# Sixteen modulation units of the qkv stage: from VectorE multiply-adds to TensorE in four column groups

## Chip, cores, metric

The kernel runs on one core of a Trainium2 chip. The metric is the device time of one execution in microseconds (us). The median of three runs of the kernel before is 2239.14 us, from 2237.79 to 2240.81.

## What is computed

One encoder block on 1024 tokens of width 1024: an adaLN modulation of the input, one wide input projection that feeds dilated window attention and an RG-LRU, a merge and output projection, then sixteen routed SwiGLU experts. Of this the change touches the modulation vector and the place in the program at which it is computed:

```python
c_act = jax.nn.silu(c)                       # c: (1, 1024)
mod = c_act @ w_ada[l] + b_ada[l]            # w_ada: (1024, 6144)
shift1, scale1, gate1, shift2, scale2, gate2 = jnp.split(mod, 6, axis=-1)
h = modulate(rms_norm(x, norm1_w[l]), shift1, scale1)
...
proj = h @ w_in
q, k, v, xr, yr, g_attn, g_lru = jnp.split(proj, IN_SPLITS, axis=-1)
q = apply_rope(rms_norm(q.reshape(b, s, N_ATTN_HEADS, HEAD_DIM), q_norm_w), positions)
```

## The kernel before

The product `c_act @ w_ada` is cut into 24 "ada units" of 256 columns, 1 MB of weights each. Units 0 to 7 (shift1, scale1) belong to the first stage, `stage_norm`. Units 8 to 23 are needed only after the mixer, and `stage_qkv` computes them beside its own work. A unit is a [128 partitions, 8 chunks, 256] tile. `ada_unit` (L331) has VectorE multiply chunk 0 by its column of `silu_c` and add the other seven (L339, L341) into `acc`, 128 x 256. `ada_sum` (L348) has TensorE add up the 128 partitions: two matmuls with a half of `acc` as weights and a column of ones as the moving side (L352), into two columns of `ps_mod`. `acc` has two halves, used in turn.

`stage_qkv` (L513) has three parts on TensorE:

- the **qk loop**: twelve projections of 128 output columns by 1024 tokens (`b.project`, L298, 48 matmuls of 512 columns each: every fp32 product is three fp32r products of high and low parts). In pass j TensorE does project(j+1), `head_sums(j)` (L715: two matmuls with 32 weight columns, each in a column group of its own) and `ada_sum(8 + j)`. ScalarE squares and scales projection j (L590, L591), splits off the high part of the weights of item j+2 (L276) and issues four small DMAs that swap halves for the rotation. VectorE runs `rotate(j-1)` (L658 to L661), `ada_unit(8 + j)`, and the low part of item j+2 (L285).
- the **v0 part** (L739 to L755): nine token tiles against 256 columns of V (L747, 216 matmuls), then `ada_sum(20)`. It needs the low parts of both v items. `spread_one` (L735) and `normalise` (L684) apply the head norms beside it.
- the **vv part** (L756 to L783): 32 steps of six matmuls against the other 512 columns of V (L771), one spread in each of the first 21; `ada_sum` 21, 22 and 23 stand in steps 5, 13 and 29.

Each engine runs its list in order, and waits only on semaphores. Weights of every kind go through one ring of three slots of 1 MB in `tiles`, fetched by SyncE in the order of `fetch_plan` (L115); a slot is fetched again when the unit three places before has been read (`ada_read`) or split (`split_ready`). `pair_done` tells ScalarE that TensorE is through with a split pair.

TensorE waits in `ada_sum` for `ada_read`, which VectorE sends at the end of `ada_unit`:

```python
pe.wait_ge(b.ada_read, u + 1)
for i in range(2):
    last = b.nc.tensor.matmul(ps_mod[:, 2 * u + i:2 * u + i + 1], acc[:, u % 2, i * P:(i + 1) * P],
                              ones_col, start=True, stop=True)
```

Of the kernel before, what the change touches and what calls it, by code (L numbers as in the profile page):

```python
# [15 lines left out]
P = 128  # L16
# [10 lines left out]
KC = D // P  # L27
# [4 lines left out]
ROWS = 32  # L32
# [8 lines left out]
UNIT = 256  # L41
# [15 lines left out]
C_ID = 0  # L57
C_ONE = C_ID + P
C_EPS = C_ONE + 1
C_SEL = C_EPS + 1  # L60
C_SIGN = C_SEL + 2 * ROWS - 2
C_M0 = C_SIGN + 1
C_M1 = C_M0 + WINDOW
# [16 lines left out]
def constants():  # L80

    c = np.zeros((P, C_END), np.float32)
    p = np.arange(P)
    c[:, C_ID:C_ID + P] = np.eye(P)
    c[:, C_ONE] = 1.0

    c[:, C_SEL + ROWS - 2:C_SEL + ROWS] = (p[:, None] // HD == np.arange(2)[None, :]) / HD
    half = HD // 2
    c[:, C_SIGN] = np.where(p % HD < half, -1.0, 1.0)
    far = NEG  # L90
    y = np.arange(WINDOW)
    c[:, C_M0:C_M1] = np.where(np.abs(y[None] - HD - p[:, None]) <= 64, 0.0, far)

    rank = lambda u: 2 * p + u
    keys = np.concatenate([rank(0), rank(1)])
    for u in range(2):
        c[:, C_M1 + u * WINDOW:C_M1 + (u + 1) * WINDOW] = np.where(np.abs(keys[None] - rank(u)[:, None]) <= 64, 0.0, far)
    c[:, C_M2:C_TO0] = np.where(p[None] % 2 == p[:, None] % 2, 0.0, far)


    meet = p[:, None] % 16 == p[None] // 8
    c[:, C_TO0:C_TO12] = meet
    c[:, C_TO12:C_ROW12] = meet.T
    c[:, C_ROW12:C_ROW0] = p[:, None] // 16 == np.arange(TT)[None]
    tile = np.arange(TT)[None]
    c[:, C_ROW0:C_FREQ] = (p[:, None] % 4 == tile // 2) & (p[:, None] // 4 % 2 == tile % 2)
    inv = np.float32(10000.0) ** (-np.arange(half, dtype=np.float32) / np.float32(half))
    c[:, C_FREQ] = inv[p % half]
    c[:, C_EPS] = EPS
    c[:, C_PI2] = np.pi / 2  # L110
    return c


def fetch_plan():

    plan = [("ada", u, "dve") for u in range(8)]
    ada = lambda u: ("ada", u, "dve")
    plan += [("qk", 0, "dve"), ada(8)]
    for n in range(1, 6):
        plan += [("qk", n, "dve"), ada(7 + 2 * n), ada(8 + 2 * n)]  # L120
    plan += [("v", 0, "dve"), ada(19), ada(20), ada(21), ("vv", 0, "dve"), ("vv", 1, "dve"), ada(22), ada(23)]
    plan += [("xy", n, "dve") for n in range(KC)]
    plan += [("ga", 0, "dve")] + [("lru", n, "dve") for n in range(8)] + [("gl", 0, "dve"), ("attn", 0, "pe")]
    for n in range(1, 4):
        plan += [("ga", n, "dve"), ("gl", n, "dve"), ("attn", n, "pe")]
    plan += [("out", n, "dve") for n in range(4)]
    return plan
# [220 lines left out]
def ada_sum(b, pe, u, acc, acc_free, ps_mod, ones_col):  # L348
# [5 lines that stand above are left out]
    last.then_inc(acc_free, 1)  # L354
# [158 lines left out]
def stage_qkv(b, g):  # L513
# [3 lines left out]
    nc, d = b.nc, b.dram  # L517
    n_qk = 2 * QK_CHUNKS
# [4 lines left out]

    vv_steps = [(r, m, t) for r in range(2) for m in ((0, 1, 2, 3) if r == 0 else (2, 3, 4, 5)) for t in range(4)]
    vv_last = (3, 5)
    with ExitStack() as ctx:
        pos_in, folded, trig = b.sem("pos_in"), b.sem("folded"), b.sem("trig")
        sq_ready, sum_done, swap_in = b.sem("sq_ready"), b.sem("head_sums"), b.sem("swap_in")
        rot_read, rotated = b.sem("rot_read"), b.sem("qk_rotated")
# [17 lines left out]
        ps_r = b.ps("ps_spread", [P, HALF], ctx)  # L547
        ps_mod = b.ps("ps_mod1", [P, HALF], ctx)
        const, par_a, mod, cact, acc = g.const, g.par_a, g.mod, g.cact, g.acc
        proj_out = lambda j: ps_a[:, 2 * (j % 2):2 * (j % 2) + 2, :].rearrange("p a n -> p (a n)")  # L550
        spread = [ps_r[:, :], ps_s[:, 0, :], ps_s[:, 1, :]]
        lag = 6
# [10 lines left out]
        @block.sync  # L563
        def _(sp):
            sp.dma_start(pos[:, :], d["positions"].to_broadcast([P, T])).then_inc(pos_in, 16)
            b.fetch_until(sp, "vv", 1)

            b.fetch_count(sp, b.order[("xy", 2)])

# [60 lines left out]
        def _(dve):  # L630
            chain = Chain(dve, link)
# [31 lines left out]
            for j in range(n_qk):  # L663
                if j >= 1:
                    rotate(j - 1)
                ada_unit(b, dve, chain, 8 + j, acc, g.acc_free, cact)
                if j + 2 < n_qk:
                    b.split_low(dve, "qk", (j + 2) // 2, j % 2)
                else:
                    b.split_low(dve, "v", 0, j % 2)  # L670
            rotate(n_qk - 1)
            dve.wait_ge(std_ready, 2)
            nc.vector.reciprocal(rstd[:, :], rstd[:, :]).then_inc(inverted, 1)
# [11 lines left out]

            for m in range(V0_TILES - lag):
                normalise(m)
            ada_unit(b, dve, chain, 20, acc, g.acc_free, cact)
            for i in range(2):
                b.split_low(dve, "vv", 0, i)  # L690
            for k, (r, m, t) in enumerate(vv_steps):
                if V0_TILES - lag + k < n_spread:
                    normalise(V0_TILES - lag + k)
                if (r, m, t) in ((0, 0, 3), (0, 1, 3)):
                    b.split_low(dve, "vv", 1, m)
                if (r, m, t) in ((1, 2, 3), (1, 3, 3)):
                    b.split_low(dve, "vv", 2, m - 2)
                if (r, m, t) in ((0, 0, 1), (0, 2, 1), (1, 4, 2)):
                    ada_unit(b, dve, chain, {0: 21, 2: 22, 4: 23}[m], acc, g.acc_free, cact)
            dve.wait_ge(g.acc_free, 24)  # L700
            chain(nc.vector.tensor_tensor(mod[:, 16:48], ps_mod[:, 16:48], par_a[:, A_BADA + 16:A_BADA + 48],
                                          ALU.add))
# [3 lines left out]

        @block.tensor
        def _(pe):
            def head_sums(j):

                pe.wait_ge(sq_ready, 2 * j + 1)
                at = C_SEL + ROWS - 2 - 2 * j

                for h in range(2):
                    last = nc.tensor.matmul(ps_s[ROWS * h:ROWS * (h + 1), h, :], const[:, at:at + ROWS], square[:, halves[h]],  # L715
                                            start=(j == 0), stop=(j == n_qk - 1))
                last.then_inc(sum_done, 1)

            b.project(proj_out(0), "qk", 0, 0, g.h_hi, g.h_lo)
            for j in range(n_qk):  # L720
                if j + 1 < n_qk:
                    if j:
                        pe.wait_ge(sq_ready, 2 * j)
                    b.project(proj_out(j + 1), "qk", (j + 1) // 2, (j + 1) % 2, g.h_hi, g.h_lo)
                head_sums(j)
                ada_sum(b, pe, 8 + j, acc, g.acc_free, ps_mod, const[:, C_ONE:C_ONE + 1])

            def spread_one(m):
                j, h = divmod(m, 2)
# [9 lines left out]
            for t in range(V0_TILES):  # L739
# [12 lines left out]
                    pe.sem_inc(b.pair_done, 2)  # L752
                if t >= lag:
                    spread_one(t - lag)
            ada_sum(b, pe, 20, acc, g.acc_free, ps_mod, const[:, C_ONE:C_ONE + 1])  # L755
            for k, (r, m, t) in enumerate(vv_steps):  # L756
                if t == 0:
                    pe.wait_ge(b.split_ready, vv_item(m) + 1)
                first, final = m == (0, 2)[r], m == vv_last[r]
                if first:  # L760
                    pe.wait_ge(v_read, V0_TILES + t + 1 if r else V0_TILES if t == 0 else V0_TILES - 4 + t)
                tile = 4 * r + t
                for c in range(2):
                    chunk = vv_chunk(m) + c

                    def tok(h):
                        by_class = h[:, chunk, :].rearrange("p (a u c) -> p c u a", u=2, c=4)
                        return by_class[:, tile // 2, tile % 2, :]
                    w = lambda ring: b.shaped(ring, "vv", vv_item(m) % 2)[:, c, :]
                    for x, (a, y) in enumerate(((g.h_hi, b.hi), (g.h_lo, b.hi), (g.h_hi, b.lo))):  # L770
                        last = nc.tensor.matmul(ps_a[:, t, :], tok(a), w(y), start=(first and c == 0 and x == 0),  # L771
                                                stop=(final and c == 1 and x == 2))
                if final:
                    last.then_inc(v_ps, 1)
                    if t == 3 and r == 1:
                        pe.wait_ge(v_ps, V0_TILES + 4 * r + 4)
                        pe.sem_inc(b.pair_done, 1)
                elif t == 3 and (r, m) not in ((0, 2), (0, 3)):
                    last.then_inc(b.pair_done, 1)
                if V0_TILES - lag + k < n_spread:  # L780
                    spread_one(V0_TILES - lag + k)
                if (r, m, t) in ((0, 1, 1), (0, 3, 1), (1, 5, 1)):
                    ada_sum(b, pe, {1: 21, 3: 22, 5: 23}[m], acc, g.acc_free, ps_mod, const[:, C_ONE:C_ONE + 1])  # L783


def stage_attention(b, g):
# [1368 lines left out]
```

## Time and profile before

| | |
|---|---|
| median of 3 runs | 2239.14 us |
| the profiled execution, its own time | 2239.04 us |
| span of the profiled execution | 2237.3 us |
| TensorE (PE) busy | 2073.4 us, 93% |
| VectorE (DVE) busy | 1623.4 us, 73% |
| ScalarE (ACT) busy | 1253.9 us, 56% |
| qkv stage | about 62.5 to 327 us of the span |

Times in the rows are microseconds from the start of the span. "PEclk" is the clock granted to TensorE as a share of 2.4 GHz. A matmul is listed with the time until its result is out, so successive ones overlap, and what one costs is the distance from its start to the next one's start. An fp32 matmul (both sides plain fp32, as `head_sums`, `ada_sum`) shows as two records.

### The profile page before, as it was taken

What the parts mean: (1) busy time and instruction counts of PE and PEld (TensorE: products, weight loads), DVE (VectorE), ACT (ScalarE), POOL (GpSimd) and SP (SyncE); (2) the same over time, 40 slices, a digit from 0 to 9 for tenths busy, and PEclk for the clock granted to TensorE, in tenths of its full rate; (3) what the DMA queues carried; (4) which work ended last, traced back from release to release, by engine and by line L of the source; (5) the groups of instructions that cost most, each with busy time, mean ns of one, the idle gap of its engine ahead of it and who ended that gap; (6) DMA issues with size and microseconds to landing.
All of it is one profiled execution on the core that took longest, in us unless ns stands there. A gap on an engine that the chain in (4) does not pass through costs nothing. (4 is left out here: it accounts for less than half of the span.)

```text
span 2237.3 us, 25723 instructions
## 1 busy us (share of the span) xinstructions
PE 2073.4 (93%) x9859; PEld 1691.3 (76%) x9859; DVE 1623.4 (73%) x1568; ACT 1253.9 (56%) x1144; POOL 121.2 (5%) x90
## 2 busy tenths in 40 slices
PE   3999989999979999989289999999999999999998
PEld 2777777788868777668168888888888888888886
DVE  7677547678875322245768988988998989898886
ACT  5322127277764311132257777777777777777774
POOL 0000000000000000000300000000000000000000
PEclk9999999999989999999689999999999999999999
DMA  8455110121102111123479999999999999999994
GB/s 296 132 157 170 60 57 2 42 63 43 43 19 94 62 43 43 64 93 123 178 284 369 390 385 391 383 375 379 393 388 389 380 377 385 392 389 382 380 382 158
DMA packets 245849, 510.85 MB, mean 228 GB/s; under 512 B 7660, under 2 KB 65304, under 8 KB 245784
## 3 DMA queue, kind: packets, MB, share of 16 engines
q1 hardware_dynamic: 237552, 485.75, 58.0%
q0 software_dynamic: 5632, 17.83, 3.4%
q10 hardware_dynamic: 2600, 6.38, 1.2%
q8 instruction: 44, 0.72, 0.1%
q14 instruction: 21, 0.17, 0.0%
HBM read 486.87 MB, written 16.78 MB: 225 GB/s over the span
## 5 line engine op out<-in xcount | busy, mean ns | idle before, releaser
L1960 DVE TENSOR_TENSOR h_lo<-tiles,h_hi 128x2048 fp32r<-128x2048 f32 x252 | 565.9, 2287 | 74.5 <-ACT h_hi L1927 72.9
L1927 ACT ACTIVATE h_hi<-tiles 128x2048 fp32r<-128x2048 f32 x252 | 468.7, 1911 | 79.7 <-PE ps_down L2036 46.8
L1960 DVE TENSOR_TENSOR third_split<-tiles,third_split 128x2048 fp32r<-128x2048 f32 x128 | 287.4, 2286 | 41.6 <-ACT third_split L1927 40.3
L1927 ACT ACTIVATE third_split<-tiles 128x2048 fp32r<-128x2048 f32 x128 | 238.0, 1910 | 39.5 <-PE ps_down L2036 25.7
L2036 PE MATMUL ps_gu<-h_hi,moe_x_hi 128*128 128x512 f32 x640 | 251.9, 394 | 2.5 <-DVE moe_x_lo L1966 2.5
L2036 PE MATMUL ps_gu<-h_lo,moe_x_hi 128*128 128x512 f32 x640 | 250.3, 391 | 0.0
L2036 PE MATMUL ps_gu<-h_hi,moe_x_lo 128*128 128x512 f32 x640 | 250.0, 391 | 0.0
L2036 PE MATMUL ps_gu<-third_split,moe_x_hi 128*128 128x512 f32 x768 | 240.1, 394 | 0.0
L298 PE MATMUL ps_projected<-h_hi,hi_ring 128*128 128x512 f32 x512 | 201.5, 394 | 5.9 <-ACT tiles L1425 4.5
L298 PE MATMUL ps_projected<-h_lo,hi_ring 128*128 128x512 f32 x512 | 200.4, 391 | 0.0
L298 PE MATMUL ps_projected<-h_hi,lo_ring 128*128 128x512 f32 x512 | 200.3, 391 | 0.0
L285 DVE TENSOR_TENSOR lo_ring<-tiles,hi_ring 128x1024 fp32r<-128x1024 f32 x68 | 82.8, 1221 | 153.6 <-ACT hi_ring L276 153.5
L2036 PEld LDWEIGHTS ps_gu<-third_split,moe_x_hi 128*128 128x128 f32 x768 | 141.8, 188 | 28.3
L2036 PE MATMUL ps_down<-h_hi,moe_h_hi 128*128 128x512 f32 x384 | 152.4, 397 | 0.0
L2036 PE MATMUL ps_gu<-third_split,moe_x_lo 128*128 128x512 f32 x384 | 150.0, 391 | 0.0
L2036 PE MATMUL ps_down<-h_hi,moe_h_lo 128*128 128x512 f32 x384 | 149.8, 390 | 0.0
L2036 PE MATMUL ps_down<-h_lo,moe_h_hi 128*128 128x512 f32 x384 | 149.6, 389 | 0.0
L2036 PEld LDWEIGHTS ps_gu<-h_hi,moe_x_hi 128*128 128x128 f32 x640 | 120.8, 189 | 27.6 <-issue 2.7
L2036 PEld LDWEIGHTS ps_gu<-h_hi,moe_x_lo 128*128 128x128 f32 x640 | 120.8, 189 | 25.6
L2036 PEld LDWEIGHTS ps_gu<-h_lo,moe_x_hi 128*128 128x128 f32 x640 | 120.8, 189 | 24.6
L298 PEld LDWEIGHTS ps_projected<-h_hi,hi_ring 128*128 128x128 f32 x512 | 96.9, 189 | 29.3 <-ACT tiles L1425 4.9
L276 ACT ACTIVATE hi_ring<-tiles 128x1024 fp32r<-128x1024 f32 x68 | 71.1, 1051 | 81.9 <-PE ps_proj L771 37.8
(315 smaller groups left out, 3674.4 us busy)
## 6 DMA issues: line engine op xcount, KB each, us to landing
tiles<-in_w_gate SPq DMA_DIRECT2D x64, 2048.0 KB, 9.8
tiles<-in_w_up SPq DMA_DIRECT2D x64, 2048.0 KB, 10.1
tiles<-in_w_down SPq DMA_DIRECT2D x64, 2048.0 KB, 11.2
tiles<-in_w_ada SPq DMA_DIRECT2D x24, 1024.0 KB, 7.2
tiles<-in_w_in SPq DMA_DIRECT2D x17, 1024.0 KB, 5.3
tiles<-in_w_in SPq DMA_DIRECT2D x16, 512.0 KB, 4.9
tiles<-in_w_lru_branch SPq DMA_DIRECT2D x8, 1024.0 KB, 4.9
v<-v ACTq DMA_DIRECT2D x48, 128.0 KB, 2.4
```

Source lines behind the costliest of these rows:

```text
L276: self.nc.scalar.activation(self.shaped(self.hi, kind, k % 2), self.item(kind, n, i), ACT.Copy).then_inc(self.hi_ready, 1)
L285: self.nc.vector.tensor_tensor(self.shaped(self.lo, kind, k % 2), self.item(kind, n, i), self.shaped(self.hi, kind, k % 2).bitcast(F32), A ...
L298: last = self.nc.tensor.matmul(out2[:, cols], w[:, c, :], a[:, c, cols], start=(c == 0 and w is whi and a is moving_hi), stop=(c == KC - 1 ...
L1927: nc.scalar.activation(half(w_hi(t), i), half(raw_tile(g, t), i), ACT.Copy).then_inc(hi_ready, 1)
L1960: nc.vector.tensor_tensor(half(w_lo(t), i), half(raw_tile(g, t), i), half(w_hi(t), i).bitcast(F32), ALU.subtract).then_inc(lo_ready, 1)
L2036: ins = nc.tensor.matmul(bank, a, w(t)[:, cols], start=start and m == 0, stop=stop and m == 2)
```

## The change

`ada_unit` is no longer used in `stage_qkv`. Units 8 to 23 are multiplied by TensorE. `ada_rows(u)` is eight fp32 matmuls: chunk c of the unit is the moving side (256 columns), the column c of `silu_c`, broadcast to 32 columns, the weights. Chunk c goes to column group c % 4, that is to rows 32 (c % 4) onward of a half bank in `ps_spread`, and each group adds up two chunks. VectorE copies the 128 x 256 result to `acc`. `ada_add(u)` is the old pair of matmuls, with a moving column that is 1 in every 32nd row, so that the four groups are added once each.

In pass j of the qk loop TensorE now does project(j+1), `ada_add` of the units of pass j-1, `ada_rows` of the first unit of the pass, `head_sums(j)`, and `ada_rows` of the second, if there is one. Passes 0, 2, 4, 6 and 8 have two units, 1, 3, 5, 7, 9 and 10 one. The v0 and vv parts have no ada work left. The fetch plan puts three units between two of the projections' weights, where there were two, and none behind the v weights.

```diff
@@ fetch_plan
     for n in range(1, 6):
-        plan += [("qk", n, "dve"), ada(7 + 2 * n), ada(8 + 2 * n)]
-    plan += [("v", 0, "dve"), ada(19), ada(20), ada(21), ("vv", 0, "dve"), ("vv", 1, "dve"), ada(22), ada(23)]
+        plan += [("qk", n, "dve")] + [ada(6 + 3 * n + i) for i in range(3)]
+    plan += [("v", 0, "dve"), ("vv", 0, "dve"), ("vv", 1, "dve")]
@@ stage_qkv
+    units = {0: [8, 9]}
+    for n in range(1, 6):
+        units[2 * n - 1] = [7 + 3 * n]
+        units[2 * n] = [8 + 3 * n] + ([9 + 3 * n] if n < 5 else [])
...
+        ps_ada = lambda u: ps_r[:, u % 2 * UNIT:(u % 2 + 1) * UNIT]
@@ sync
-            b.fetch_until(sp, "vv", 1)
@@ vector, qk loop
-                ada_unit(b, dve, chain, 8 + j, acc, g.acc_free, cact)
                 if j + 2 < n_qk:
                     b.split_low(dve, "qk", (j + 2) // 2, j % 2)
                 else:
                     b.split_low(dve, "v", 0, j % 2)
+                for u in units.get(j, []):
+                    dve.wait_ge(b.ada_read, u + 1)
+                    dve.wait_ge(g.acc_free, u - 1)
+                    nc.vector.tensor_copy(acc[:, u % 2, :], ps_ada(u)).then_inc(ada_copied, 1)
...
-            ada_unit(b, dve, chain, 20, acc, g.acc_free, cact)
...
-                if (r, m, t) in ((0, 0, 1), (0, 2, 1), (1, 4, 2)):
-                    ada_unit(b, dve, chain, {0: 21, 2: 22, 4: 23}[m], acc, g.acc_free, cact)
@@ tensor
+            def ada_rows(u):
+                b.arrived(pe, "ada", u)
+                if u > 8:
+                    pe.wait_ge(ada_copied, u - 8)
+                w = b.unit("ada", u)
+                for c in range(KC):
+                    at = ROWS * (c % 4)
+                    last = nc.tensor.matmul(ps_ada(u)[at:at + ROWS, :], cact[:, c:c + 1].to_broadcast([P, ROWS]),
+                                            w[:, c, :], start=(c < 4), stop=(c >= 4))
+                last.then_inc(b.ada_read, 1)
+            def ada_add(u):
+                pe.wait_ge(ada_copied, u - 7)
+                for i in range(2):
+                    last = nc.tensor.matmul(ps_mod[:, 2 * u + i:2 * u + i + 1], acc[:, u % 2, i * P:(i + 1) * P],
+                                            const[:, C_FOUR:C_FOUR + 1], start=True, stop=True)
+                last.then_inc(g.acc_free, 1)
...
+                for u in units.get(j - 1, []):
+                    ada_add(u)
+                for u in units.get(j, [])[:1]:
+                    ada_rows(u)
                 head_sums(j)
-                ada_sum(b, pe, 8 + j, acc, g.acc_free, ps_mod, const[:, C_ONE:C_ONE + 1])
+                for u in units.get(j, [])[1:]:
+                    ada_rows(u)
...
-            ada_sum(b, pe, 20, acc, g.acc_free, ps_mod, const[:, C_ONE:C_ONE + 1])
...
-                if (r, m, t) in ((0, 1, 1), (0, 3, 1), (1, 5, 1)):
-                    ada_sum(b, pe, {1: 21, 3: 22, 5: 23}[m], acc, g.acc_free, ps_mod, const[:, C_ONE:C_ONE + 1])
```

The order of TensorE at the end of the qk loop, before (L715 is `head_sums` 10 and 11, L352 `ada_sum` 18 and 19, L747 the v0 part):

```order
604 L298 MATMUL ps_proj<-h_hi,lo_ring 128x512
605 L715 MATMUL ps_headsums<-v,const 32x512 x2
606 L352 MATMUL ps_mod<-const,acc 128x1 x2
607 L715 MATMUL ps_headsums<-v,const 32x512 x2
608 L352 MATMUL ps_mod<-const,acc 128x1 x2
609 L747 MATMUL ps_proj<-hi_ring,h_hi 128x256
```

The same place with the change (L733 is `ada_add`, L726 `ada_rows`, L743 `head_sums`, L781 the v0 part):

```order
618 L300 MATMUL ps_proj<-h_hi,lo_ring 128x512
619 L733 MATMUL ps_mod<-const,acc 128x1 x2
620 L726 MATMUL ps_spread<-tiles,silu_c 32x256 x8
621 L743 MATMUL ps_headsums<-v,const 32x512 x2
622 L733 MATMUL ps_mod<-const,acc 128x1 x2
623 L743 MATMUL ps_headsums<-v,const 32x512 x2
624 L781 MATMUL ps_proj<-hi_ring,h_hi 128x256
```

The sum of the last unit now stands ahead of the last `head_sums`, and the eight matmuls of unit 23 ahead of the one before it; nothing of the ada work is left between `head_sums` 11 and the v0 part.

VectorE at the same place, before (L285 low parts, L658 to L661 the rotation):

```order
95 L285 TENSOR_TENSOR lo_ring<-tiles,hi_ring 128x1024
96 L658 TENSOR_TENSOR rotated<-v 128x1024
97 L659 TENSOR_TENSOR v<-v 128x1024
98 L661 TENSOR_TENSOR tiles<-rotated,v 128x128x2x4
99 L339 TENSOR_SCALAR acc<-tiles,silu_c 128x256
100 L341 SCALAR_TENSOR_TENSOR acc<-tiles,silu_c,acc 128x256 x7
101 L285 TENSOR_TENSOR lo_ring<-tiles,hi_ring 128x1024
```

and with the change (L682 is the new copy):

```order
90 L287 TENSOR_TENSOR lo_ring<-tiles,hi_ring 128x1024
91 L682 COPY acc<-ps_spread 128x256
92 L667 TENSOR_TENSOR rotated<-v 128x1024
93 L668 TENSOR_TENSOR v<-v 128x1024
94 L670 TENSOR_TENSOR tiles<-rotated,v 128x128x2x4
95 L287 TENSOR_TENSOR lo_ring<-tiles,hi_ring 128x1024
96 L682 COPY acc<-ps_spread 128x256
```

Eight instructions ahead of the low part became one copy behind it.

## Rows read from the trace of the kernel before

**Rows 1.** Windows: width, busy PE, PEld, DVE, ACT, POOL (count), PEclk, DMA, GB/s.
```profile
100.00:150.00 50.00, 50.00 (x226) 38.09 (x224) 35.10 (x46) 11.91 (x12) 0.00 (x0) 1.00 0.57 172
...
219.90:224.30 4.40, 4.37 (x20) 4.37 (x21) 4.22 (x3) 0.11 (x1) 0.00 (x0) 0.50 0.73 247
...
94.00:96.00 2.00, 2.00 (x11) 1.65 (x10) 2.00 (x3) 0.00 (x0) 0.00 (x0) 1.00 0.00 0
206.00:208.00 2.00, 2.00 (x11) 1.65 (x10) 0.00 (x0) 0.00 (x0) 0.00 (x0) 1.00 1.10 333
```

**Rows 2.** VectorE groups of instructions, 60 to 330 us.
```profile
L341 DVE SCALAR_TENSOR_TENSOR acc<-tiles,silu_c,acc 128x256 f32<-128x256 f32 x112 | 54.3, 485 | 4.0
```

**Rows 3.** Timeline of TensorE: start, length, engine, line, operands, count, idle before.
```profile
98.69 0.39 PE L298 MATMUL ps_proj<-h_lo,hi_ring 128*128 128x512 f32 x1
98.92 0.39 PE L298 MATMUL ps_proj<-h_hi,lo_ring 128*128 128x512 f32 x1
99.24 1.05 PE L715 MATMUL ps_headsums<-v,const 128*32 128x512 f32 x4
100.22 0.61 PE L352 MATMUL ps_mod<-const,acc 128*128 128x1 f32 x4
100.69 0.49 PE L298 MATMUL ps_proj<-h_hi,hi_ring 128*128 128x512 f32 x1
```

**Rows 4.** Timeline of TensorE in the attention stage.
```profile
379.98 1.31 PE L893 MATMUL ps_o<-tiles,v 128*64 128x128 f32 x20
```

**Rows 5.** Timeline of TensorE, end of the qk loop.
```profile
211.91 1.05 PE L715 MATMUL ps_headsums<-v,const 128*32 128x512 f32 x4
...
214.13 1.05 PE L715 MATMUL ps_headsums<-v,const 128*32 128x512 f32 x4 [0.64 <-ACT v L590]
218.80 1.01 PE L352 MATMUL ps_mod<-const,acc 128*128 128x1 f32 x4 [3.61 <-DVE acc L341]
219.93 0.58 PE L747 MATMUL ps_proj<-hi_ring,h_hi 128*128 128x256 f32 x1
```

**Rows 6.** Timelines of VectorE (two rows) and ScalarE (two rows), same place.
```profile
210.57 1.23 DVE L658 TENSOR_TENSOR rotated<-v 128x1024 f32<-128x1024 f32 x1 [5.80 <-DMA v<-v]
...
214.77 0.33 DVE L339 TENSOR_SCALAR acc<-tiles,silu_c 128x256 f32<-128x256 f32 x1
...
213.06 1.02 ACT L590 ACTIVATE v<-ps_proj 128x1024 f32<-128x1024 f32 x1 [9.54 <-PE ps_headsums L715]
...
214.97 1.06 ACT L276 ACTIVATE hi_ring<-tiles 128x1024 fp32r<-128x1024 f32 x1
```

**Rows 7.** Timelines of TensorE and ScalarE, end of the v0 part.
```profile
249.37 0.46 PE L735 MATMUL ps_headsums<-rstd_split,head_rows 64*128 64x512 f32 x1
254.52 1.01 PE L352 MATMUL ps_mod<-const,acc 128*128 128x1 f32 x4 [4.69 <-DVE acc L341]
255.66 0.82 PE L771 MATMUL ps_proj<-hi_ring,h_hi 128*128 128x512 f32 x1
...
249.54 1.99 ACT L276 ACTIVATE hi_ring<-tiles 128x1024 fp32r<-128x1024 f32 x2
```

**Rows 8.** Timeline of TensorE inside the vv part.
```profile
262.05 0.49 PE L735 MATMUL ps_headsums<-rstd_split,head_rows 64*128 64x512 f32 x1
...
286.73 0.49 PE L735 MATMUL ps_spread<-rstd_split,head_rows 64*128 64x512 f32 x1
...
288.93 0.50 PE L735 MATMUL ps_headsums<-rstd_split,head_rows 64*128 64x512 f32 x1
```

**Rows 9.** Timeline of TensorE, end of the vv part.
```profile
318.15 0.41 PE L771 MATMUL ps_proj<-hi_ring,h_lo 128*128 128x512 f32 x1
318.40 0.41 PE L771 MATMUL ps_proj<-lo_ring,h_hi 128*128 128x512 f32 x1
321.43 0.61 PE L352 MATMUL ps_mod<-const,acc 128*128 128x1 f32 x4 [2.62 <-DVE acc L341]
...
325.85 0.63 PE L771 MATMUL ps_proj<-lo_ring,h_hi 128*128 128x512 f32 x1
```

More of the change, by code:

```diff
@@ L59 @@
 C_EPS = C_ONE + 1
-C_SEL = C_EPS + 1
+C_FOUR = C_EPS + 1
+C_SEL = C_FOUR + 1
 C_SIGN = C_SEL + 2 * ROWS - 2
@@ L85, in constants @@
     c[:, C_ONE] = 1.0
+    c[:, C_FOUR] = p % ROWS == 0
     c[:, C_SEL + ROWS - 2:C_SEL + ROWS] = (p[:, None] // HD == np.arange(2)[None, :]) / HD
@@ L525, in stage_qkv @@
     vv_last = (3, 5)
+    units = {0: [8, 9]}
+    for n in range(1, 6):
+        units[2 * n - 1] = [7 + 3 * n]
+        units[2 * n] = [8 + 3 * n] + ([9 + 3 * n] if n < 5 else [])
     with ExitStack() as ctx:
+        ada_copied = b.sem("ada_copied")
         pos_in, folded, trig = b.sem("pos_in"), b.sem("folded"), b.sem("trig")
@@ L724, in _ @@
                     b.project(proj_out(j + 1), "qk", (j + 1) // 2, (j + 1) % 2, g.h_hi, g.h_lo)
+                for u in units.get(j - 1, []):
+                    ada_add(u)
+                for u in units.get(j, [])[:1]:
+                    ada_rows(u)
                 head_sums(j)
-                ada_sum(b, pe, 8 + j, acc, g.acc_free, ps_mod, const[:, C_ONE:C_ONE + 1])
+                for u in units.get(j, [])[1:]:
+                    ada_rows(u)
+            assert units[n_qk - 2][-1] == 23
             def spread_one(m):
```

## Prediction, made before the changed kernel was run

> **What bounds the kernel now.** I read the windows of the span first. In the qk loop TensorE is busy 50.00 of 50 us at the full clock and VectorE 35.10 [rows 1]: the loop costs what TensorE's own list costs, and VectorE works beside it. The 112 multiply-adds of the sixteen units, 54.3 us of VectorE [rows 2], lie under it. Then I read the timeline of TensorE for places where it waits after all. There are three, all in `ada_sum`: 3.61 us in front of the v0 part [rows 5], 4.69 us in front of the vv part [rows 7], and 2.62 us in step 29 of it [rows 9]. At all three the engine that is waited for is VectorE at L341. After each the clock falls to half for some microseconds (0.50 from 219.90 to 224.30 [rows 1]). So the change has three idle places and their half clock to win, about 16 us all told, and pays for it in a loop where TensorE has no free time.
>
> **Cost 1: the rows in the loop.** `ada_rows` is eight fp32 matmuls, sixteen records of 256 columns. The nearest row is `head_sums`: two fp32 matmuls of 512 columns, in two column groups, four records. From 99.24 to the next start at 100.22 it takes 0.98 us [rows 3]. Its whole length is 1.05 us, which leaves room for only two rounds of 512 columns: the two groups run at once, and a round takes 0.49 us, or 0.245 for 256 columns. The other row is L893, 20 records of 128 columns in two groups of 64, 1.31 us from first start to last end [rows 4]; without some 0.27 for the last record's length, the nine distances between ten rounds take 1.04 us, 0.115 each, so 0.23 for 256 columns. If all four groups run at once, a unit is four rounds: 0.92 us by the one row, 0.98 by the other. I take 0.93, since only the other holds a change of shape. If only two run at once, it is eight rounds, 1.84 to 1.96; if none, twice that. The trace shows two groups at once and never four. I take four, because nothing in the two rows shows the second group costing anything, and keep two for the range.
>
> The Trainium skill, "TensorEngine Tiling (Array Packing)", Key Properties, says that tiles operate independently and lists four tiles of 128 x 32. By it the four-way price holds, and the two-way case below falls away.
>
> The Trainium skill, "TensorE: Matmul & The Clock Gate", Step-by-step, gives some 62 ns per MATMUL for decoding by the sequencer. By that alone sixteen records would be 0.99 us, and the sum below 0.9 us higher. The 20 records above start within 1.04 us, 55 ns each [rows 4], so the trace does not show that floor here.
>
> When project(11) ends, fifteen units have been multiplied (8 to 22): 15 x 0.93 = **+13.95 us**.
>
> **Cost 2: the sums move into the loop.** By the same point `ada_add` has run for units 8 to 21, fourteen, where `ada_sum` had run for ten. One costs 0.47 us (100.22 to 100.69 [rows 3]): **+1.9 us**. The four that they stand for leave later parts and are booked there. The changes between the column-group shape and the full shape cost about 0.09 us (0.32 from 98.92 to 99.24, against 0.23 between projections [rows 3]); there are two a pass before and after, so nothing.
>
> **What hides the rest.** The new copy on VectorE reads 128 x 256 and should last as L339 does, 0.33 us [rows 6]. `ada_rows` of a second unit waits for the copy of the first; `head_sums`, 0.98 us, stands between them and covers it. The copy also waits for `ada_read`, and behind it stand `rotate(j)` and the next low part. After the copy at the end of a pass they take some 4.2 us (210.57 to 214.77 [rows 6]) and 1.2 us, and the low part is needed one pass later, over 12 us away. If that cover went, every pass would pay; nothing in the rows says so. SyncE's queue now has four fetches in two passes instead of three. The DMA share is 0.57 [rows 1]; a third more, over passes that are 2 us longer, is about 0.65. The fetch of a projection's weights waits for a unit read a whole pass earlier, so it comes well ahead of its use. I book nothing.
>
> **Gain 1: end of the loop.** Let E be the end of project(11), 211.82 before (`head_sums` starts at 211.91 [rows 5], 0.09 for the shape). The v0 part began at 219.93, E + 8.1. With the change: sum 0.47, rows 0.93, `head_sums` 10 to E + 2.5; ScalarE then starts 1.15 us after that `head_sums` began (211.91 to 213.06), and its split is 2.97 us after its start (213.06 to the end of the row at 214.97 [rows 6]), so E + 5.5. VectorE copies unit 23 at about E + 1.65, rotates from E + 2.0 to E + 6.2, splits to E + 7.4, and v0 starts at E + 7.5: **-0.6 us** only. The 3.9 us of `ada_unit` go, but the copy now holds the rotation, which had started before E, until after it. TensorE still idles some 3 us there.
>
> **Gain 2: before vv.** ScalarE has the first high part at 250.55 (two in 1.99 from 249.54 [rows 7]), a low part takes 1.2 us, so vv starts at 251.85 instead of 255.66: **-3.8 us**, with `ada_sum(20)` in it.
>
> **Gain 3: inside and at the end of vv.** `ada_sum` 21 and 22 go: -0.94. Behind 318.40 there are twelve more matmuls, the last of which starts at 325.85; at the 0.245 us spacing of 318.15 to 318.40 they would take 2.94 instead of 7.45 [rows 9]: -4.5, the idle time, the sum and the half clock together. **-5.4 us**.
>
> **Clock.** Before, the half clock costs v0 about 2.2 us (half of 4.4 [rows 1]). In vv the second spread starts at 262.05, 6.39 us after 255.66; at full clock it is one step of 2.20 (286.73 to 288.93 [rows 8]) and six matmuls of 0.245 = 3.7, so 2.7 us are lost. Afterwards the idle places are about 3.0 us and 2.0 us (249.84 to 251.85). The bracketed waits of 2.62 to 4.69 us were each followed by half clock. I take it that the first is again, at the same 2.2 us, and the second loses 1.3, half of what it did: **-1.4 us**.
>
> **Sum.** 13.95 + 1.9 - 0.6 - 3.8 - 5.4 - 1.4 = +4.65 us. The profiled execution took 2239.04 us, 0.1 under the median of 2239.14: **2243.7 us**. 0.2% is 4.5 us, about what a measurement here can tell from no change, so this lies just past it. Its own range is 2239.7 to 2247.5: rows at 0.90 or 1.05, and each half clock there or not.
>
> **Rivals.**
> - **Two groups at a time.** Each unit costs 1.84 to 1.96 us, 0.97 more than 0.93: 15 x 0.97 = 14.5, 2258.2 us. For it: no row shows more than two. Against it: nothing there slows with the second.
> - **The clock stays up at both shorter idle places** (the side of no change). Their 2.2 and 1.3 us go: +1.15, 2240.2 us. For it: the idle places shrink from 3.61 and 4.69. It decides if the clock survives a wait of 3 us; a wait of 2.62 did not leave it alone [rows 9].
> - **TensorE streams faster with VectorE quiet** (faster than before). Projection matmuls start every 0.23 us [rows 3], where 512 columns at 2.4 GHz are 0.213. If VectorE's reads cost the whole 0.017, the eleven projections of 48 behind the first give back 528 x 0.017 = 9.0 us: 2234.7, and 2231 with the clock up too. It beats the kernel before from 0.009 us a matmul. Against it: eleven matmuls touch a 2 us window both with VectorE busy 2.00 and with 0.00 [rows 1].
> - **The cover is too thin**: TensorE waits for a copy between two units or for weights. A wait of 1 us in each of six two-pass rounds is +6: 2250 us. For it: the copy stands behind other work of VectorE, and the ring carries a third more.
>
> That the change does not do what it says is ruled out by the order of instructions.
>
> **How the numbers follow.** Forecast 0.44, two groups 0.22, clock up 0.18, freer stream 0.06, thin cover 0.10. The forecast sits at the edge of 0.2%: 0.25 of it slower, 0.19 within. Slower by over 0.2%: 0.25 + 0.22 + 0.10 = 0.57. Within 0.2%: 0.19 + 0.18 = 0.37. Faster: 0.06. The range goes from 2237.5, a little under the case of the clock, to 2259, which takes in most of the two-group case.
>
> **What would show it.** Right: sixteen records of L726 spanning about 1.1 us with four starting together; a pass with two units of about 14.3 us (48 x 0.226 + 0.47 + 1.86 + 0.98 + 0.18), one with one of about 13.8; project(11) ending near 227.7; v0 starting 7.5 us behind it; TensorE idle near 2 us before vv and not at all in it. Wrong: records of L726 starting two at a time; TensorE waiting at L726 or L733 for VectorE or a DMA; projection matmuls starting closer than 0.225 us; the v0 part starting earlier than E + 7.

## The result, and the profile after

The changed kernel takes 2243.33 us in the median of 16 runs (2241.59 to 2244.43), the kernel before 2238.95 us (2237.72 to 2240.81). The ratio is 1.0018, with a 95% interval from 1.0010 to 1.0026: slower, by 4.4 us. In a second comparison, on another chip, it was 2243.06 against 2240.38 us, ratio 1.0014 (1.0005 to 1.0023), 2.7 us. The forecast was 2243.7. A trace is of one execution: the changed kernel's took 2241.59 us, the shortest of its sixteen, and the one of before 2239.04 us, near its median.

The windows of the changed kernel (columns as in [rows 1]) show the trade. In the qk loop TensorE is as full as before, and VectorE has fallen from 35.10 to 22.43 busy us of 50, which nobody needed:

```profile
100.00:150.00 50.00, 50.00 (x304) 37.63 (x303) 22.43 (x22) 11.91 (x12) 0.00 (x0) 1.00 0.58 177
...
232.80:237.00 4.20, 4.20 (x22) 4.20 (x23) 2.61 (x3) 0.98 (x1) 0.00 (x0) 0.59 0.88 248
```

The timeline of TensorE at the end of a pass with one unit, and of the next one with two, answers to [rows 3]:

```profile
99.80 0.40 PE L300 MATMUL ps_proj<-h_hi,lo_ring 128*128 128x512 f32 x1
100.03 0.95 PE L733 MATMUL ps_mod<-const,acc 128*128 128x1 f32 x8
100.91 1.07 PE L726 MATMUL ps_spread<-tiles,silu_c 128*32 128x256 f32 x16
101.80 1.03 PE L743 MATMUL ps_headsums<-v,const 128*32 128x512 f32 x4
102.76 0.50 PE L300 MATMUL ps_proj<-h_hi,hi_ring 128*128 128x512 f32 x1
...
113.80 0.50 PE L733 MATMUL ps_mod<-const,acc 128*128 128x1 f32 x4
114.23 1.07 PE L726 MATMUL ps_spread<-tiles,silu_c 128*32 128x256 f32 x16
115.12 1.03 PE L743 MATMUL ps_headsums<-v,const 128*32 128x512 f32 x4
115.96 1.06 PE L726 MATMUL ps_spread<-tiles,silu_c 128*32 128x256 f32 x16
116.94 0.50 PE L300 MATMUL ps_proj<-h_hi,hi_ring 128*128 128x512 f32 x1
```

A unit takes 0.89 us from its first start to the next operation's (100.91 to 101.80). The sixteen records lie within 1.07 us, the last of them 0.38 long, so all start within 0.69: four rounds of 0.22 us, four groups at once (with two groups, in a2 below, the same records take twice as long). By the Trainium skill, "TensorEngine Tiling (Array Packing)", Key Properties, tiles load and multiply in parallel; the trace agrees with these 0.22 us a round.

The end of the loop and the beginning of v0 on TensorE, answering to [rows 5], and the same stretch on VectorE and ScalarE, answering to [rows 6]:

```profile
225.47 0.50 PE L733 MATMUL ps_mod<-const,acc 128*128 128x1 f32 x4
225.90 1.07 PE L726 MATMUL ps_spread<-tiles,silu_c 128*32 128x256 f32 x16
226.79 1.03 PE L743 MATMUL ps_headsums<-v,const 128*32 128x512 f32 x4
227.75 0.61 PE L733 MATMUL ps_mod<-const,acc 128*128 128x1 f32 x4
228.99 1.05 PE L743 MATMUL ps_headsums<-v,const 128*32 128x512 f32 x4 [0.64 <-ACT v L599]
232.80 0.39 PE L781 MATMUL ps_proj<-hi_ring,h_hi 128*128 128x256 f32 x1 [2.76 <-DVE lo_ring L287]
```

```profile
227.04 0.42 DVE L682 COPY acc<-ps_spread 128x256 f32<-128x256 f32 x1 [7.50 <-PE ps_spread L726]
227.38 1.22 DVE L667 TENSOR_TENSOR rotated<-v 128x1024 f32<-128x1024 f32 x1
...
231.54 1.21 DVE L287 TENSOR_TENSOR lo_ring<-tiles,hi_ring 128x1024 fp32r<-128x1024 f32 x1
...
229.83 1.06 ACT L278 ACTIVATE hi_ring<-tiles 128x1024 fp32r<-128x1024 f32 x1
```

The beginning of the vv part, and its end (the next stage starts at L887), answering to [rows 7, 9]:

```profile
264.36 0.82 PE L804 MATMUL ps_proj<-hi_ring,h_hi 128*128 128x512 f32 x1 [2.06 <-DVE lo_ring L287]
...
328.03 0.41 PE L804 MATMUL ps_proj<-lo_ring,h_hi 128*128 128x512 f32 x1
329.38 0.34 PE L887 MATMUL ps_projected<-k_rest,tiles 64*128 64x128 f32 x1 [0.94 <-PEq L533]
```

The three waits of 3.61, 4.69 and 2.62 us are now 2.76, 2.06 and none. Part by part, from the starts on TensorE in the two traces (the attention stage began at 327.42 before):

| part | before, us | after, us | difference | forecast |
|---|---|---|---|---|
| loop start to the end of project(11) | 62.54 to 211.91 | 62.65 to 225.47 | +13.45 | +15.85 |
| to the start of v0 | 8.02 | 7.33 | -0.69 | -0.6 |
| v0 to the start of vv | 35.73 | 31.56 | -4.17 | -3.8 and 0 of clock |
| vv to the next stage | 71.76 | 65.02 | -6.74 | -5.4 and -1.4 of clock |
| sum | | | +1.85 | +4.65 |

### The profile page after: what moved, and what is told of

Same layout as the page of the kernel before. It is cut to its first block and busy times, and to the rows that moved or that the text cites. A ratio compares the mean times of both kernels' runs of the same rounds, so it can differ in the third digit from the quotient of the medians.

```text
span 2239.8 us, 26139 instructions
## 1 busy us (share of the span) xinstructions
PE 2081.7 (93%) x10115; PEld 1700.0 (76%) x10115; DVE 1571.8 (70%) x1456; ACT 1253.9 (56%) x1144; POOL 121.2 (5%) x90
```

## Experiments

The kernels a1 to a4 share one chip and one set of runs of the kernel before, 2240.38 us; b1 to b4 share another, 2239.86 us. Differences from before are taken within each set.

### a1: the changed kernel again

No edit.

> The changed kernel once more, unaltered. The 16 runs have a median of 2243.33 us, but the profiled one was their quickest, 2241.59, and its trace accounts for only +2.0 us at the end of the qkv stage. Theory A (the placed half clock): a second trace has the same work and one or two half-clock stretches longer or in other places, which accounts for 1 to 2 us more. Theory B (the rest of the program): the qkv stage ends at the same place, about 329.4 us, and the missing 2 us lie behind it. Time 2243.3 under both.

Measured: 2243.06 us, ratio 1.0014 (1.0005 to 1.0023). The second trace has the same passes and the same waits:

```profile
PE ps_proj L781 <- DVE lo_ring L287: 2.8, 1, 2.8
PE ps_proj L804 <- DVE lo_ring L287: 2.1, 1, 2.1
```

Its loop starts at 63.00, 0.35 later, its stage ends at 330.04 instead of 329.38, and its span is 2240.8 instead of 2239.8 us. Against the trace of before that is +2.6 at the end of the stage and +3.5 over the span. From the loop's start to the end of the stage the two traces of the changed kernel take 266.73 and 267.04 us, before 264.88. So 1.9 and 2.2 us come from this stage, 0.1 and 0.5 lie ahead of it and 0.5 and 0.9 behind it, where no instruction was changed. Theory A is right for no more than 0.3 us of the difference between the two traces. I have no cause for the rest that a run would show; runs of one kernel differ by as much.

### a2: two column groups

```diff
-                    at = ROWS * (c % 4)
-                    ... w[:, c, :], start=(c < 4), stop=(c >= 4))
+                    at = ROWS * (c % 2)
+                    ... w[:, c, :], start=(c < 2), stop=(c >= KC - 2))
```

The copy and the sum then take 64 partitions.

> ada_rows in two column groups, so eight rounds a unit where there were four. Theory A: TensorE's list is the bound of the loop and every round of 0.216 us is paid: 16 x 4 x 0.216 = 13.8 us more, 2257.1 us. Rival B: the loop is paced by something else (the ring of weights, VectorE's queue, the copy), and part of the added rounds is hidden: less than 7 us more, under 2250 us.

Measured: 2259.75 us, ratio 1.0088 (1.0072 to 1.0103), 16.7 us above a1. Theory A holds; the trace shows that nothing of the added rounds is hidden. TensorE in a pass with two units:

```profile
117.76 0.39 PE L300 MATMUL ps_proj<-h_hi,lo_ring 128*128 128x512 f32 x1
118.08 0.60 PE L733 MATMUL ps_mod<-const,acc 64*128 64x1 f32 x4
118.61 1.92 PE L726 MATMUL ps_spread<-tiles,silu_c 128*32 128x256 f32 x16
120.36 1.03 PE L743 MATMUL ps_headsums<-v,const 128*32 128x512 f32 x4
```

The unit takes 1.75 us (118.61 to 120.36): 0.86 more, 13.8 for sixteen. The other 2.9 were not in my sum. Here the sum matmuls contract 64 partitions, a shape of their own, and both changes cost: the sum starts 0.32 us after the last projection matmul instead of 0.23, and takes 0.53 instead of 0.43. Two tenths in each of ten passes are 2. In the trace, loop start to the end of project(11) is 178.82 us against 163.03 in a1: 13 for fifteen units, these 2, and 0.8 because the first two projections took 24.66 instead of 23.87 us, with more of them at half clock. The Trainium skill, "TensorEngine Tiling (Array Packing)", Key Properties, says that a change of tiling mode drains the array; these tenths agree.

### a3: all sixteen units on VectorE, but inside the loop

```diff
-                ada_unit(b, dve, chain, 8 + j, acc, g.acc_free, cact)
+                for u in units.get(j, [])[:1]:
+                    ada_unit(b, dve, chain, u, acc, g.acc_free, cact)
                 if j + 2 < n_qk:
                     b.split_low(dve, "qk", (j + 2) // 2, j % 2)
                 else:
                     b.split_low(dve, "v", 0, j % 2)
+                for u in units.get(j, [])[1:]:
+                    ada_unit(b, dve, chain, u, acc, g.acc_free, cact)
...
-                ada_sum(b, pe, 8 + j, acc, g.acc_free, ps_mod, const[:, C_ONE:C_ONE + 1])
+                for u in units.get(j - 1, [])[1:] + units.get(j, [])[:1]:
+                    ada_sum(b, pe, u, acc, g.acc_free, ps_mod, const[:, C_ONE:C_ONE + 1])
```

The kernel before, with the fetch plan of the change; `units` has one unit in even passes and two in odd ones, 0 to 10.

> No ada_rows at all: the units stay on VectorE as before, but all sixteen stand in passes 0 to 10 of the qk loop (one in even passes, two in odd ones, the second behind the low part), with the fetch order of the change. Theory A: what the change gains comes from where the units stand and not from who multiplies them; VectorE has room in the loop (35 of 50 us busy), so only four sums of 0.45 us are paid, v0 starts some 2.5 us earlier behind the loop, and v0 and vv gain 4.2 and 6.7 as in the changed kernel: 11 to 12 us under before, 2227 to 2228 us. Rival B: VectorE is late. A pass with two units is 13.4 us of VectorE work against 12.5 of TensorE, TensorE waits for low parts or sums in odd passes, 1 us or more in each of five: 2232 to 2240 us.

Measured: 2228.35 us, ratio 0.9948 (0.9934 to 0.9961): 12.0 us under before, 14.7 under the changed kernel. The loop in its windows, and all of TensorE's waits for another engine in the stage that are 0.3 us or more:

```profile
100.00:150.00 50.00, 50.00 (x229) 38.36 (x229) 44.50 (x67) 12.02 (x12) 0.00 (x0) 1.00 0.71 222
```

```profile
PE ps_proj L748 <- DVE lo_ring L285: 2.2, 1, 2.2
PE ps_proj L771 <- DVE lo_ring L285: 2.1, 1, 2.1
```

VectorE is at 44.50 of 50 and TensorE never waits for it inside the loop. Rival B falls. What the change gained came from taking the units out of the v0 and vv parts, and VectorE had room for all of them: v0 to vv is 32.60 us here and vv to the next stage 65.07, against 35.73 and 71.76 before.

### a4: eleven on VectorE, five on TensorE

As a3, but the second unit of an odd pass goes through `ada_rows` in four column groups:

```diff
+                for u in units.get(j - 1, [])[1:]:
+                    ada_add(j - 1, u)
+                for u in units.get(j, [])[:1]:
+                    ada_sum(b, pe, u, acc, g.acc_free, ps_mod, const[:, C_ONE:C_ONE + 1])
+                for u in units.get(j, [])[1:]:
+                    ada_rows(j, u)
                 head_sums(j)
```

> Eleven units on VectorE (one in each of passes 0 to 10), five on TensorE in four column groups (in passes 1, 3, 5, 7, 9). Theory A: five units cost 5 x 0.87 = 4.4 us and four more sums 1.8, the end of the loop is 2.5 shorter, v0 and vv gain 4.2 and 6.7: about 7 us under before, 2231.5 to 2232 us, and 4.4 above the kernel with all sixteen on VectorE if that one does not wait. Rival B (VectorE late): this one is quicker than that one.

Measured: 2232.38 us, ratio 0.9968 (0.9957 to 0.9979), 8.0 under before and 4.0 above a3; five units at 0.89 are 4.4. The trace of a4 has 3.6 us more than that of a3 in the loop behind its first two projections: the 4.4, less 0.8 that the new order of sums, `head_sums` and projections saves. A unit moved to TensorE costs what TensorE spends on it, and VectorE, relieved, gives nothing back.

### b1: half of the rows

```diff
-                for c in range(KC):
+                for c in range(4):
                     at = ROWS * (c % 4)
-                    ... w[:, c, :], start=(c < 4), stop=(c >= 4))
+                    ... w[:, c, :], start=True, stop=True)
```

This kernel leaves out half of the products, so its modulation vector is not the right one.

> The changed kernel with ada_rows cut to its first four matmuls; chunks 4 to 7 of units 8 to 23 are left out of the modulation. The weights still arrive, the copies and sums stay. Theory A (every round on TensorE is paid): 16 x 2 rounds of 0.216 us = 6.9 us under the changed kernel, 2236 us, which is 3 us under the kernel before. Rival B: a loop paced by the ring or by VectorE gives back less than 3 us.

Measured: 2235.69 us, ratio 0.9985 (0.9976 to 0.9994), 4.2 us under before where the changed kernel was 2.7 and 4.4 above it. Theory A again: 6.9 expected, 6.9 to 8.6 measured. A unit is 0.45 us:

```profile
113.28 0.64 PE L726 MATMUL ps_spread<-tiles,silu_c 128*32 128x256 f32 x8
113.73 1.03 PE L743 MATMUL ps_headsums<-v,const 128*32 128x512 f32 x4
```

### b2: unit 23 one pass earlier

```diff
-        units[2 * n] = [8 + 3 * n] + ([9 + 3 * n] if n < 5 else [])
+        units[2 * n] = [8 + 3 * n, 9 + 3 * n] if n < 5 else []
+    units[9] = [22, 23]
```

> The changed kernel with unit 23 in pass 9 instead of pass 10, so that no copy stands in front of the rotation that holds the last low part. Theory A (the prediction's: the copy holds the rotation and so the v0 part): the v0 part starts 2 us sooner behind the loop, 2241 us. Rival B: ScalarE's order (two reads of the projection, then the high part) is nearly as long as the rotation: the last high part is ready 5.4 us less one low part after head_sums(10) begins whatever VectorE does, only 0.6 us are to be had and 0.45 go to the sum of unit 23 that now stands in front of head_sums(10): no change, 2243 us.

Measured: 2242.08 us, ratio 1.0016 (1.0007 to 1.0025). v0 starts 170.7 us after the loop (63.56 to 234.29), against 170.2 and 170.4 in the two traces of the changed kernel. The first two projections, slowed by half clock for different times, took 24.42, 23.66 and 23.87 us of that; without them it is 146.3 against 146.5 and 146.5. Rival B, which left 0.15 us to win, is right: not the copy but ScalarE's order sets it. The rotation is over at 232.0 and the low part waits for the high one:

```profile
230.05 1.97 DVE L671 TENSOR_TENSOR k_rest<-rotated,v 128x1024 f32<-128x1024 f32 x1
233.01 1.22 DVE L287 TENSOR_TENSOR lo_ring<-tiles,hi_ring 128x1024 fp32r<-128x1024 f32 x1 [1.00 <-ACT hi_ring L278]
```

This trace shows something else. TensorE idles 2.16 us before v0 and 2.06 before vv, as long as elsewhere, and the clock stays at 1.00 in both places (the first two rows, of b2). In the changed kernel, with 2.76 and 2.06 us, it fell in both (the 0.59 above; the third row here for vv), and in a3, with 2.15 and 2.07, too (the last two rows):

```profile
234.30:238.00 3.70, 3.70 (x31) 3.70 (x32) 1.18 (x2) 1.28 (x1) 0.00 (x0) 1.00 0.93 245
264.40:270.00 5.60, 5.60 (x19) 4.63 (x20) 2.41 (x3) 0.00 (x0) 0.00 (x0) 1.00 0.00 0
```

```profile
264.40:270.00 5.60, 5.60 (x14) 3.85 (x14) 1.73 (x2) 0.00 (x0) 0.00 (x0) 0.71 0.00 0
```

```profile
220.00:224.00 4.00, 4.00 (x19) 4.00 (x20) 1.49 (x2) 1.28 (x1) 0.00 (x0) 0.50 0.93 253
252.60:257.00 4.40, 4.40 (x10) 3.05 (x11) 1.75 (x2) 0.00 (x0) 0.00 (x0) 0.61 0.00 0
```

The price of a fall can be read from the same pair: v0 to vv is 30.06 us in b2 and 31.56 in the changed kernel, vv to the next stage 63.73 and 65.02. That is 1.5 and 1.3 us. It is not always so short: in b1 v0 to vv takes 32.20 us and in a3 32.60, 2.1 and 2.5 more than in b2, with the clock at 0.51 from 219.98 to 225.90 in a3.

### b3 and b4: the last high part first

In the last pass ScalarE splits the high part of the last v item ahead of its two reads of projection 11:

```diff
                 act.wait_ge(b.pair_done, item(j) + 1)
+                if j == n_qk - 1:
+                    b.split_high(act, "v", 0, 1)
...
                 if t >= 4:
                     pe.wait_ge(v_read, t - 3)
+                if t == 2:
+                    pe.wait_ge(sq_ready, 2 * n_qk)
```

b3 is a3 with it, b4 is b2 with it. The split at its old place in the last pass goes.

> All sixteen units on VectorE as in a3, and in the last pass ScalarE splits the high part of the last v item before its two reads of projection 11, as soon as that projection is done (the v0 part waits for those reads at its third tile instead). Theory A: the v0 part then waits only for head_sums(11); its idle time of 2.16 us goes, and with it the half clock at the start of the v0 part: 2.1 + 1.5 to 2 us under a3, 2224 to 2225 us. Rival B: the clock falls all the same, because TensorE is only partly busy around the two head_sums: 2226 us.

> b2 with the same early high part. Theory A: both holders of the v0 part are gone; it starts right behind head_sums(11), 2.4 us sooner than in b2, and the half clock of 1.7 us there goes too: 2239 us. Rival B (clock falls all the same): 2240.6 us.

Measured: b3 2227.41 us, ratio 0.9945 (0.9931 to 0.9959), b4 2242.81 us, ratio 1.0014 (1.0004 to 1.0023). Against before, b3 gains 12.5 us where a3 gained 12.0, and b4 loses 2.9 where b2 lost 2.2. Both theories of both runs expected more. For b4 the interval, 0.9 to 5.2 us above before, excludes both. The five runs of b3 lie 6 us apart and exclude neither; its trace does: from the end of project(11) to vv it takes 37.17 us where a3 took 38.03, 0.9 us less instead of 2 or more. v0 did start right behind `head_sums(11)` in b3, at 217.65 instead of 219.98, and then stood still at its fifth tile. TensorE, ScalarE and VectorE of b3:

```profile
229.14 0.28 PE L752 MATMUL ps_proj<-lo_ring,h_hi 128*128 128x256 f32 x1
231.60 0.39 PE L752 MATMUL ps_proj<-hi_ring,h_hi 128*128 128x256 f32 x1 [2.18 <-ACT v L614]
```

```profile
217.65 2.45 ACTq L605 DMA_DIRECT2D v<-v  x4
...
229.76 1.38 ACT L609 ACTIVATE rotated<-ps_headsums,const 32x512 f32<-32x512 f32 x2 [8.29 <-DVE k_rest L663]
231.17 0.94 ACT L614 ACTIVATE v<-ps_proj 128x256 f32<-128x256 f32 x3
```

```profile
225.33 1.22 DVE L660 TENSOR_TENSOR rotated<-v 128x1024 f32<-128x1024 f32 x1 [8.37 <-DMA v<-v]
```

v0 has four result banks. The fifth tile needs ScalarE to have read the first, and ScalarE stands in the root of the head sums, which waits for the last rotation, which waits 8.37 us for its swaps. The wait of 2.15 us became one of 2.18 us, 12 us later, and the half clock moved with it (0.51 from 232.60 to 236.00). b4 shows the same wait, 2.22 us at the fifth tile. The early split also frees a weight slot earlier. In a3 and b2 all four swaps are issued before the next 1 MB fetch, and the rotation starts 4.8 us after the first of them; in b3 that fetch is issued 0.7 us ahead of the swaps and in b4 between them, and the rotation starts 7.7 and 8.2 us after the first. So it is likely that the fetch delays the swaps, but no run varied it alone.

## Why the prediction held, point by point

**The bound.** Right. TensorE's list sets the loop: a2, b1 and a4 change it by +13.8 and 2.2, -6.9 and, for a4 against a3, +4.4 us of rows and sums, and the time follows by +16.7, -6.9 to -8.6, and +4.0.

**Cost 1.** The mechanism was right, the size 0.04 us a unit too high (0.93 against 0.89). One sentence about the profile was wrong: that the trace of before never shows four groups at once. The router stage has just such matmuls. The row of before, timeline of TensorE:

```profile
1005.34 0.65 PE L1763 MATMUL ps_choice<-attn_t,router 128*32 128x128 f32 x16
```

Sixteen records of 128 columns within 0.65 us, the last about 0.27 long, leave 0.38 for three distances between four rounds: 0.13 each. With two groups at a time it would be seven. The two-way case had 0.22 of the chance and should have had next to none; the range, which went to 2259 for it, was wider than the trace allowed.

**Cost 2 and the shapes.** Booked too high. A second sum in a row costs 0.45 (0.88 for two, 100.03 to 100.91), and `head_sums` between two `ada_rows` 0.84 us (115.12 to 115.96) instead of 0.98, because the shape does not change in front of it or behind it. I had taken the 0.98 as fixed. Per pass: +1.28 with one unit (0.88 + 0.89 + 0.96 against 0.98 + 0.47), +1.69 with two, where 1.40 and 1.86 were booked. With the projections 0.02 to 0.05 us shorter each, ten passes cost 13.97 instead of 15.85: the whole error in the loop, but for 0.5 us in which the clock at the loop's start came back sooner (24.18 to 23.66 us for the first two projections). Of the 1.9 us between 15.85 and 13.97, 0.6 are the 0.04 of fifteen units, 0.8 the sums and `head_sums`, 0.5 the projections.

**What hides the rest.** Right: neither a copy nor a weight is waited for in front of L726 or L733. The copy takes 0.42 us, not 0.33.

**Gain 1.** The size was right (-0.69 against -0.6), the reason half wrong. In the changed kernel the high part is ready at 230.89 and the low part starts at 231.54, behind the rotation, so the copy costs 0.65 us there; but b2, without it, wins nothing, since ScalarE is next in line at once and the sum of unit 23 is added.

**Gains 2 and 3.** Right: vv starts 2.06 us after v0 (2.0 forecast), and nothing waits inside it.

**Clock.** The forecast let the first place fall at its old price of 2.2 us and the second at 1.3. Both fell, for 1.5 and 1.3. That it need not fall is what b2 shows, so that both fell as booked is partly luck.

**The sum.** +4.65 forecast, +4.4 and +2.7 measured in two comparisons, but +1.9 in the profiled execution against the one of before, by the table. The near hit in the first comparison is partly luck: my loop is 2.4 us too dear, and the medians hold up to 2.5 us that the trace of this stage does not. The trace is of the shortest of the sixteen runs, 1.7 us under their median, and that alone is most of it; a1 shows up to 0.5 us ahead of the stage and 0.9 behind it. The cause of that spread stays open.

**The rivals.** Two groups: refuted by the trace (0.22 us a round), and priced by a2 at 2259.75, where 2258.2 stood. Clock up at both places: not in the two traces of the changed kernel, but in b2. Freer stream: refuted; with VectorE at 22 instead of 35 busy us of 50 the first and the last of the 48 matmuls of a projection start 10.77 to 10.81 us apart, and before 10.74 to 10.79. A whole projection is a little shorter (11.00 to 11.04 us instead of 11.06 to 11.11) only because no change of shape stands behind it; a3, with VectorE at 44.5, has 11.06 to 11.12. Thin cover: refuted, no such wait.

## What to carry to other kernels

Before moving work to the engine that bounds a loop, ask whether the work has to leave its engine or only its place: VectorE's units hurt only where TensorE had nothing of its own to do, and standing inside the loop they cost no more than their sums, with VectorE busy up to 44.5 of 50 us (a3, 12 us faster than before and 14.7 than the change). Price each added operation with the shape changes that it brings or takes away, from a row with the same neighbours. And if an early start is bought, look at what the consumer's next buffer waits for: in b3 the same 2.2 us came back four tiles later.

## What I had not expected of the hardware

Two idle stretches of the same length, in front of the same parts of the program, brought the clock down in one kernel's trace and not in another's: 2.16 and 2.06 us with the clock at 1.00 behind both in b2, 2.15 and 2.07 with 0.50 and 0.61 in a3. Behind the waits at the fifth tile, 2.18 us in b3 and 2.22 in b4, it is 0.51 and 1.00. What decides between them, no run here shows. So a saved or lost fall, 1.3 to 2.5 us here, belongs in the range of a forecast, not in its sum.

Four fp32 column groups cost TensorE no more for a round than two: 0.22 us for 256 columns with four groups, and 0.22 with two in a2 (1.75 us for eight rounds).

By the Trainium skill, "TensorE: Matmul & The Clock Gate", Step-by-step, the sequencer needs some 62 ns for a MATMUL where its microcode does the decoding. The prediction counted the sixteen records of a unit as sixteen such instructions, but a unit is eight, two records each. The records start 46 ns apart on average (within 0.69 us), the matmuls one in 0.11 us (eight in 0.89). So the 62 ns are no floor for records, and whether they are one for matmuls no row here shows.
